# A state-space mixer's per-batch tables on GpSimd: real and imaginary parts side by side

### What does this kernel compute?

```python
lam_bar = jnp.exp(lam * dt)
b_bar = ((lam_bar - 1.0) / lam)[..., None] * b_mat
bu = jnp.einsum('blgp,gnp->blgn', u, b_bar)
...
_, states = lax.associative_scan(_linear_recurrence_combine, (a_seq, bu), axis=1)
y = jnp.real(jnp.einsum('blgn,gpn->blgp', states, c_mat))
```

### What does the change do?

Both tables get their real and imaginary parts next to each other within a pair, so that one instruction covers both: a product with the real factor, a product with the imaginary factor on the swapped operand (its sign folded in), and a sum. Each table takes three GpSimd instructions in place of six, each twice as wide. The operands in the new order are made once, ahead of the batches: `power_re`, `power_im`, `fine_pair` and `fine_cross` by VectorE, `c_cross` and `coarse_pair` by GpSimd. VectorE's and TensorE's reads of the tables follow the new order; ScalarE's two copies into a reading table become one. `powr`, `pow_t` and `fine` move into memory that the weights take later, and VectorE waits for the last reading table before it clears `sq_sum`.

```diff
-        read = sb("read", [P, 3, 2, PB, T + 1, GROUP], scope=s5)
-        read_t = sb("read_t", [P, PB, T, GROUP], scope=s5)
+        read = sb("read", [P, 3, PB, 2, T + 1, GROUP], scope=s5)
+        read_t = sb("read_t", [P, PB, 2, T, GROUP], scope=s5)
...
-        turn = sb("turn", [P, 2, 2, PB, CS], scope=s5)
-        turn_t = sb("turn_t", [P, 2, PB, TA, TA], scope=s5)
+        turn = sb("turn", [P, 2, PB, 2, CS], scope=s5)
+        turn_t = sb("turn_t", [P, PB, 2, TA, TA], scope=s5)
...
-                shape = [P, PB, TA, TA]
-                fr, fi = (fine[:, i, pr, 0:TA].unsqueeze(2).to_broadcast(shape) for i in range(2))
-                gr, gi = (coarse[:, i, pr, 0:TA].unsqueeze(3).to_broadcast(shape) for i in range(2))
-                tr, ti = (turn[:, b % 2, i, :, 0:TA * TA].rearrange("p r (a f) -> p r a f", f=TA) for i in range(2))
-                nc.gpsimd.tensor_tensor(tr, gr, fr, ALU.mult)
-                nc.gpsimd.tensor_tensor(turn_t[:, 0], gi, fi, ALU.mult)
-                nc.gpsimd.tensor_tensor(ti, gr, fi, ALU.mult)
-                step(nc.gpsimd.tensor_tensor(turn_t[:, 1], gi, fr, ALU.mult))
-                nc.gpsimd.tensor_tensor(tr, tr, turn_t[:, 0], ALU.subtract)
-                nc.gpsimd.tensor_tensor(ti, ti, turn_t[:, 1], ALU.add).then_inc(turn_ready, 1)
+                shape = [P, GB, TA, TA]
+                grid = turn[:, b % 2].rearrange("p r i c -> p (r i) c")[:, :, 0:TA * TA]
+                cross = turn_t[:].rearrange("p r i a f -> p (r i) a f")
+                f, f_cross = (tab[:, pr].rearrange("p r i f -> p (r i) f").unsqueeze(2).to_broadcast(shape) for tab in (fine_pair, fine_cross))
+                g_re, g_im = (coarse_pair[:, i, pr].rearrange("p r i a -> p (r i) a").unsqueeze(3).to_broadcast(shape) for i in range(2))
+                nc.gpsimd.tensor_tensor(grid.rearrange("p n (a f) -> p n a f", f=TA), g_re, f, ALU.mult)
+                step(nc.gpsimd.tensor_tensor(cross, g_im, f_cross, ALU.mult))
+                nc.gpsimd.tensor_tensor(grid, grid, cross.rearrange("p n a f -> p n (a f)"), ALU.add).then_inc(turn_ready, 1)
 
             def reads(b):
 
                 pr = slice(b * PB, (b + 1) * PB)
                 if b >= 3:
                     pool.wait_ge(y_ready, b - 2)
-                rr, ri = read[:, b % 3, 0], read[:, b % 3, 1]
-                cr = nat["c_re"][:, pr, :].unsqueeze(2)
-                ci = nat["neg_c_im"][:, pr, :].unsqueeze(2)
-                shape = [P, PB, T, GROUP]
-                lr = powr[:, 0, 1:T + 1, pr].rearrange("p t r -> p r t").unsqueeze(3).to_broadcast(shape)
-                li = powr[:, 1, 1:T + 1, pr].rearrange("p t r -> p r t").unsqueeze(3).to_broadcast(shape)
-                crb, cib = cr.to_broadcast(shape), ci.to_broadcast(shape)
-                nc.gpsimd.tensor_tensor(rr[:, :, 1:, :], crb, lr, ALU.mult)
-                step(nc.gpsimd.tensor_tensor(read_t[:], cib, li, ALU.mult))
-                nc.gpsimd.tensor_tensor(rr[:, :, 1:, :], rr[:, :, 1:, :], read_t[:], ALU.add)
-                step(nc.gpsimd.tensor_tensor(ri[:, :, 1:, :], cib, lr, ALU.mult))
-                step(nc.gpsimd.tensor_tensor(read_t[:], crb, li, ALU.mult))
-                nc.gpsimd.tensor_tensor(ri[:, :, 1:, :], ri[:, :, 1:, :], read_t[:], ALU.subtract).then_inc(read_ready, 1)
+                shape = [P, GB, T, GROUP]
+                table = read[:, b % 3].rearrange("p r i t q -> p (r i) t q")[:, :, 1:, :]
+                cross = read_t[:].rearrange("p r i t q -> p (r i) t q")
+                c, c_x = (tab[:, pr].rearrange("p r i q -> p (r i) q").unsqueeze(2).to_broadcast(shape) for tab in (c_pair, c_cross))
+                l_re, l_im = (tab[:, pr].rearrange("p r i t -> p (r i) t").unsqueeze(3).to_broadcast(shape) for tab in (power_re, power_im))
+                nc.gpsimd.tensor_tensor(table, c, l_re, ALU.mult)
+                step(nc.gpsimd.tensor_tensor(cross, c_x, l_im, ALU.mult))
+                flat_table = table.rearrange("p n t q -> p n (t q)")
+                nc.gpsimd.tensor_tensor(flat_table, flat_table, cross.rearrange("p n t q -> p n (t q)"), ALU.add).then_inc(read_ready, 1)
 
             pool.wait_ge(nat_copied, 4)
+            nc.gpsimd.tensor_copy(c_cross[:, :, 0], c_pair[:, :, 1])
+            step(nc.gpsimd.tensor_copy(c_cross[:, :, 1], c_pair[:, :, 0]))
             nc.gpsimd.memset(k_toep[:, 0], 0.0).then_inc(zeros_made, 1)
...
+            nc.gpsimd.tensor_copy(coarse_pair[:, 0], coarse[:, 0, :, 0:TA].unsqueeze(2).to_broadcast([P, PAIRS, 2, TA]))
+            step(nc.gpsimd.tensor_copy(coarse_pair[:, 1], coarse[:, 1, :, 0:TA].unsqueeze(2).to_broadcast([P, PAIRS, 2, TA])))
...
-            step(nc.vector.memset(pow_t[:, 0, 0, 0:1], 0.0))
-            nc.vector.memset(pow_t[:, 0, 0, 0:1], 0.0).then_inc(powers_ready, 1)
+            by_pair = powr[:, :, 1:, :].rearrange("p i t r -> p i r t")
+            nc.vector.tensor_copy(power_re[:], by_pair[:, 0].unsqueeze(2).to_broadcast([P, PAIRS, 2, T]))
+            nc.vector.tensor_copy(power_im[:, :, 0], by_pair[:, 1])
+            TS(power_im[:, :, 1], by_pair[:, 1], -1.0, None, ALU.mult).then_inc(powers_ready, 1)
...
-            nc.vector.memset(pow_t[:, 0, 0, 0:1], 0.0).then_inc(fine_ready, 1)
+            nc.vector.tensor_copy(fine_pair[:], fine[:, :, :, 0:TA].rearrange("p i r f -> p r i f"))
+            TS(fine_cross[:, :, 0], fine[:, 1, :, 0:TA], -1.0, None, ALU.mult)
+            nc.vector.tensor_copy(fine_cross[:, :, 1], fine[:, 0, :, 0:TA]).then_inc(fine_ready, 1)
...
-                tr, ti = (flat(turn[:, b % 2, i]).unsqueeze(1).to_broadcast([P, 2, PB * CS]) for i in range(2))
+                tr, ti = (turn[:, b % 2, :, i].unsqueeze(1).to_broadcast([P, 2, PB, CS]) for i in range(2))
...
-                TT(cross, v, ti, ALU.mult)
-                step(TT(v, v, tr, ALU.mult))
+                TT(zt[:], v4, ti, ALU.mult)
+                step(TT(v4, v4, tr, ALU.mult))
```

More of the change, by code:

```diff
@@ L114, in trunk @@
         raw = sb("raw", [P, 2, KB, 2 * P])
+        powers = ExitStack()
+        powr = sb("powr", [P, 2, T + 1, PAIRS], scope=powers)
+        pow_t = sb("pow_t", [P, 2, 4, PAIRS], scope=powers)
+        fine = sb("fine", [P, 2, PAIRS, TA + 1], scope=powers)
+        powers.close()
         w_high = sb("w_high", [P, 2, KB, P], F32R, align=STREAM_LINE)
@@ L148, in trunk @@
         table_t = sb("table_t", [P, 2, PAIRS, TA // 2], scope=early)
+        fine_cross = sb("fine_cross", [P, PAIRS, 2, TA], scope=early)
+        coarse_pair = sb("coarse_pair", [P, 2, PAIRS, 2, TA], scope=early)
         early.close()
@@ L192, in trunk @@
         u_state = sb("u_state", [P, GROUPS, C], scope=s5)
-        nat = {k: sb("nat_" + k, [P, PAIRS, GROUP], scope=s5) for k in ("b_re", "b_im", "c_re", "neg_c_im")}
+        nat = {k: sb("nat_" + k, [P, PAIRS, GROUP], scope=s5) for k in ("b_re", "b_im")}
+        c_pair = sb("c_pair", [P, PAIRS, 2, GROUP], scope=s5)
+        c_cross = sb("c_cross", [P, PAIRS, 2, GROUP], scope=s5)
+        power_re = sb("power_re", [P, PAIRS, 2, T], scope=s5)
+        power_im = sb("power_im", [P, PAIRS, 2, T], scope=s5)
+        fine_pair = sb("fine_pair", [P, PAIRS, 2, TA], scope=s5)
         bbar_pair = sb("bbar_pair", [P, 2, PAIRS, 2 * GROUP], scope=s5)
         lam_t = sb("lam_t", [P, len(LAM_NAMES), PAIRS], scope=s5)
-        powr = sb("powr", [P, 2, T + 1, PAIRS], scope=s5)
-        fine = sb("fine", [P, 2, PAIRS, TA + 1], scope=s5)
         coarse = sb("coarse", [P, 2, PAIRS, TA + 1], scope=s5)
-        pow_t = sb("pow_t", [P, 2, 4, PAIRS], scope=s5)
         s5.close()
@@ L639, in side @@
                 nc.scalar.copy(decay_row[:, b % 2, :, 1:], lam_t[:, 4, pr].unsqueeze(2).to_broadcast([P, PB, CS - 1]))
-                nc.scalar.copy(turn[:, b % 2, :, :, TA * TA], coarse[:, :, pr, TA]).then_inc(side_ready, 1)
+                nc.scalar.copy(turn[:, b % 2, :, :, TA * TA], coarse[:, :, pr, TA].rearrange("p i r -> p r i")).then_inc(side_ready, 1)
             def read_starts(b):
@@ L646, in read_starts @@
                     act.wait_ge(y_ready, b - 2)
-                nc.scalar.copy(read[:, b % 3, 0, :, 0, :], nat["c_re"][:, pr, :])
-                nc.scalar.copy(read[:, b % 3, 1, :, 0, :], nat["neg_c_im"][:, pr, :]).then_inc(starts_ready, 1)
+                nc.scalar.copy(read[:, b % 3].rearrange("p r i t q -> p (r i) t q")[:, :, 0, :],
+                               c_pair[:, pr].rearrange("p r i q -> p (r i) q")).then_inc(starts_ready, 1)
             def lags(b):
@@ L911, in natural @@
                 dve.wait_ge(nat_tr, i + 1)
-                TS(nat[k][:].rearrange("p r q -> p q r"),
+                dst = nat[k][:] if i < 2 else c_pair[:, :, i - 2]
+                TS(dst.rearrange("p r q -> p q r"),
                    banks[:, 4 + i % 2, 0:GROUP * PAIRS].rearrange("p (q r) -> p q r", q=GROUP), sign, None, ALU.mult).then_inc(nat_copied, 1)
@@ L998, in _ @@
             wi = lam_t[:, 3].unsqueeze(2).to_broadcast([P, PAIRS, GROUP])
```

(10 more changed lines are left out.)

### What does the profiler show before the change?

The page is one execution under the profiler, slowest core; times in us unless marked ns, Lnnn a source line. Parts: engine busy times, 40 slices in busy tenths (PEclk is TensorE's granted clock), DMA queues, the critical chain, the costliest instruction groups (busy, mean ns, idle before and its releaser), DMA issues.

```text
span 1215.6 us, 20049 instructions
## 1 busy us (share of the span) xinstructions
PE 1149.1 (95%) x8147; PEld 1027.3 (85%) x8147; DVE 566.5 (47%) x833; ACT 410.0 (34%) x698; POOL 199.9 (16%) x181
## 2 busy tenths in 40 slices
PE   4488889999999999999999989999999999999997
PEld 4376789999999999999999866668888888888886
DVE  5788743554344333334444345545443433444443
ACT  5723222332222222223332355543332322323332
POOL 3989700002111211100000000000211112110000
PEclk9997679999999999999999999989999999999999
DMA  7224332232223232222223311113233332323222
GB/s 133 73 61 104 85 88 93 82 105 70 90 84 104 69 103 88 76 70 95 95 89 110 110 48 36 36 35 104 76 97 104 104 95 79 102 74 95 95 96 90
DMA packets 119384, 104.58 MB, mean 86 GB/s; under 512 B 21868, under 2 KB 117216, under 8 KB 119008
## 3 DMA queue, kind: packets, MB, share of 16 engines
q1 hardware_dynamic: 108968, 99.58, 26.9%
q10 hardware_dynamic: 10368, 4.33, 1.5%
HBM read 98.11 MB, written 5.24 MB: 85 GB/s over the span
## 4 chain that ended last, share of the span: by engine, by line
issue 43%; PE 43%; POOL 6%; DVE 4%; ACT 1%; DMA 1%; SPq 0%; ACTq 0%; POOLq 0%; DVEq 0%
PE banks L1267 39%; POOL gate L551 2%; PE banks L1384 1%; PE banks L1379 1%; DMA raw_c_re<-in_ssm_c_re 1%; ACT u_row L608 1%; POOL read L513 0%; POOL read L508 0%; POOL read L510 0%; POOL read_t L512 0%; POOL read L511 0%; POOL read_t L509 0%; POOL turn L494 0%; PE banks L1341 0%; PE banks L1328 0%
## 5 line engine op out<-in xcount | busy, mean ns | idle before, releaser
L573 ACT CAST w_high<-raw 128x1024 fp32r<-128x1024 f32 x188 | 197.1, 1049 | 587.2 <-PE banks L1267 587.2
L872 DVE TENSOR_TENSOR w_low<-raw,w_high 128x1024 fp32r<-128x1024 f32 x188 | 230.6, 1227 | 215.2 <-ACT w_high L573 215.0
L1267 PE MATMUL banks<-x_high,w_high 128*128 128x512 f32 (+2 forms) x1184 | 321.8, 324 | 1.0 <-DVE x_low L1082 1.0
L1267 PE MATMUL banks<-x_high,w_low 128*128 128x512 f32 (+2 forms) x1184 | 319.5, 323 | 0.0
L1267 PE MATMUL banks<-x_low,w_high 128*128 128x512 f32 (+2 forms) x1184 | 318.3, 322 | 0.0
L1267 PEld LDWEIGHTS banks<-x_high,w_high 128*128 128x128 f32 x1184 | 199.8, 190 | 19.6 <-issue 2.0
L1267 PEld LDWEIGHTS banks<-x_low,w_high 128*128 128x128 f32 x1184 | 199.6, 189 | 16.2
L1267 PEld LDWEIGHTS banks<-x_high,w_low 128*128 128x128 f32 x1184 | 198.8, 189 | 16.5
L551 POOL TENSOR_TENSOR gate<-gate,rstd_row 128x528 f32<-128x528 f32 (+1 forms) x44 | 79.2, 1800 | 391.5 <-ACT gate L752 391.5
L1267 PE MATMUL banks<-a_high,w_high 128*128 128x256 f32 (+2 forms) x528 | 140.4, 320 | 0.0
L1267 PE MATMUL banks<-a_high,w_low 128*128 128x256 f32 (+2 forms) x528 | 140.2, 320 | 0.0
(11 more groups left out here) (268 smaller groups left out, 1227.4 us busy)
## 6 DMA issues: line engine op xcount, KB each, us to landing
raw<-in_ffn_w_gate SPq DMA_DIRECT2D x22, 1024.0 KB, 5.3
raw<-in_ffn_w_up SPq DMA_DIRECT2D x22, 1024.0 KB, 5.3
raw<-in_ffn_w_down SPq DMA_DIRECT2D x16, 768.0 KB, 4.3
raw<-in_ffn_w_down SPq DMA_DIRECT2D x16, 640.0 KB, 4.1
raw<-in_attn_w_qkv SPq DMA_DIRECT2D x6, 1024.0 KB, 5.0
raw<-in_ssm_w_glu_b SPq DMA_DIRECT2D x4, 1024.0 KB, 5.1
raw<-in_ssm_w_glu_a SPq DMA_DIRECT2D x4, 1024.0 KB, 5.5
k_toep<-k_dram SPq DMA_DIRECT2D x64, 64.0 KB, 2.2
```

Source lines behind the costliest of these rows:

```text
L573: nc.scalar.copy(w_high[:, j], raw[:, slot, :, j * P:(j + 1) * P]).then_inc(w_rounded, 1)
L872: nc.vector.tensor_tensor(w_low[:, j], raw[:, slot, :, j * P:(j + 1) * P], w_high[:, j], ALU.subtract).then_inc(w_split, 1)
L1267: ins = nc.tensor.matmul(banks[:, bank + h, b0:b0 + cn], w[:, j, k, :], xx[:, first_k + k, c0 + base:c0 + base + cn], start=start and k == ...
```

### What were the times without the change?

| what | before |
|---|---|
| median of three runs | 1217.22 us |
| profiled execution, its own time | 1218.4 us |
| its span | 1215.6 us |
| TensorE busy | 1149.1 us (95%) |
| VectorE busy | 566.5 us (47%) |
| GpSimd busy | 199.9 us (16%) |
| busy tenths of the first six of 40 slices, VectorE | 5 7 8 8 7 4 |
| the same, GpSimd | 3 9 8 9 7 0 |
| granted TensorE clock in them, tenths | 9 9 9 7 6 7 |

### What was predicted before the run?

A ring of GpSimd and VectorE was taken to set the pace in the mixer's batches, TensorE close behind. 1217 + 9 (holds) + 3 (preparation) = 1229 us, between 1214 and 1239.

### Faster or slower?

Run time went up by 0.69%.

The changed kernel takes 1225.18 us (median of four runs, 1224.08 to 1225.67) against 1216.16 us before (four runs, 1213.07 to 1218.24): a ratio of 1.0069, with a 95% interval of 1.0055 to 1.0083. It is slower by 9.0 us. The profiled execution has a span of 1222.7 us.

A forecast was written before the change was run, and what follows sets the result against it.

The forecast's parts named there:

- The main cause: Mixer's batches: twice as long GpSimd instructions hold VectorE's three SBUF instructions longer; about 1.5 us per batch beyond slack, +9 us.
- GpSimd's saving: Mixer's batches: six fewer instructions save GpSimd some 0.8 us per batch, at most 6 us, lost in waiting for states.
- fixed 130 ns per instruction: GpSimd in the batches: 256 to 512 elements takes 645 to 1158 ns, so about 130 ns of each is fixed.
- The step that failed: Ahead of the batches: VectorE's six wide copies, about 2.5 us, and fine angles held a little more; +3 us.
- The way to the other side: Batches: holds fall into VectorE's slack, GpSimd alone keeps pace; 1214 us, or 1211 with preparation hidden; chance of faster 0.12.
- the ring: Mixer's batches: GpSimd and VectorE together set the pace, with TensorE close behind; GpSimd works almost without a gap.

### Why the prediction came out as it did

**The main cause, as forecast.** The kernel became 9.0 us slower because GpSimd's instructions, twice as wide, hold VectorE twice as long at each meeting on SBUF. In the trace of the changed kernel VectorE's second injection sum takes 2.47 us in place of 1.28, its first 1.62 in place of 0.84 and the rest of the rounded outputs 1.85 in place of 1.11, though none of the three was edited. With the new layout and its preparation kept and only the wide GpSimd instructions issued in halves, the kernel took 1216.66 us, as before the change (ratio 1.0002, 0.9988 to 1.0015). With one operand of those three VectorE instructions taken from PSUM, wide and narrow differed by 3.2 us in place of 9.0.

**How much of the hold reached the end.** The forecast was 2 to 2.5 us more per batch on VectorE and about 1.5 us of it beyond the slack, over six batches: 9 us. Measured were 2.7 us more on the three instructions, and 80.3 us from the first to the seventh batch's states against 71.4, which is 8.9 us or 1.5 per batch. The rest went into VectorE's waits for TensorE, which were its slack: ahead of the states they fell from 5.6 us in all to none, and ahead of the injection's products of the later batches from 2.1 us to none. That the size came out so close is in part luck: the 1.5 us had been set and not worked out, and the measured 1.5 is a mean of 0.7 us in the first two steps from batch to batch and 1.9 us in the four after them.

**The rule of the port.** One of two engines holds the other for a whole instruction: a VectorE sum issued at 115.55 us in the changed kernel waited for a GpSimd product that ended at 117.40, and that product had waited for the VectorE sum before it. The Trainium skill, "SBUF — State Buffer", section "Who interferes with whom", states that a VectorE instruction with two SBUF inputs contends with a GpSimd instruction that reads SBUF; the same page's section "Summary: rules for kernel authors" states that of two such the second to issue is blocked until the first finishes. The traces agree: with both inputs in SBUF the sums took 1.62 and 2.47 us. By "Who interferes with whom" a VectorE instruction with at most one SBUF input, outside the 2-port perf modes, doesn't contend; with one input from PSUM the sums took 0.69 and 0.68 us beside the same wide GpSimd instructions.

**GpSimd's saving.** The forecast was 0.8 us less of GpSimd per batch, lost because GpSimd then waits for the states. The saving was larger, and it was lost all the same. With an operand of the three VectorE instructions from PSUM, and so without their holds, GpSimd's twelve narrow instructions of a batch took 10.9 us from the first one's start to the last one's end and the six wide ones 9.6 us, 1.3 us less. The forecast's fixed 130 ns per instruction had come from means that contain holds: 1158 ns for 512 elements, where the unheld ones took 1.10 us. In the changed kernel GpSimd sat idle 18.9 us before its turning tables, against 4.3 us. Where the holds were taken away from both, the saving was worth 1.7 us over six batches (69.1 against 70.8 us, one trace each), not the 6 us that the forecast named as its most: VectorE's wait ahead of the states was then ended by TensorE's outputs, for 8.8 us in all with the wide instructions and 10.5 with the narrow ones. The whole kernel was no faster for it (1214.93 us wide, 1211.77 narrow).

**The step that failed: the preparation was set too high.** The sum had 3 us for VectorE's six new copies and for longer holds of the fine angles. The copies alone, put into the kernel before, cost 1.8 us by the medians with an interval that reaches zero, and moved the end of the preparation by 1.7 us in the trace. The changed kernel with its wide instructions in halves, which has the whole preparation, stood 0.5 us above the kernel before. The longer holds there cost nothing in sum: the fine angles took 10.8 us both before and after, though the longest instruction among them took 2.33 us in place of 1.60. With 1.7 in place of 3 and 8.9 for the batches, the sum would be 1216.2 + 10.6 = 1226.8 us, 1.6 us too much. That much and more is given back at the last batch: the seventh batch's states came 11.3 us later than before, the eighth's 8.7 us (168.70 against 160.04). Ahead of the eighth's states VectorE waits for ScalarE's first rounded weights, 8.6 us before and 6.5 us in the changed kernel, which comes there later. That was read from the two traces and not tried alone.

**The way to the other side.** The forecast's strongest rival was that the holds would fall into VectorE's slack, for 1214 us. They did so for 1.2 us of the 2.7 per batch, and not for the rest, so GpSimd didn't keep the pace alone.

### What carries over to other kernels?

Where two engines take turns on a port by whole instructions, the width of one engine's instruction is the other's waiting time: before fewer and wider instructions are put on GpSimd, look in the timeline at what VectorE does beside them with both operands in SBUF. If GpSimd's instructions are to stay wide, an operand in PSUM takes the VectorE instruction out of the contest (0.69 us beside them), though the run that showed it read a bank with other numbers, so what it costs to bring the right operand there isn't in its time; if not, halves cost little here (1216.66 us against 1216.18). A saving on the engine that sets the pace is worth only the distance to the next one in the ring: here, with the holds gone, GpSimd's 1.3 us per batch were worth 1.7 us over six batches in the traces.

### What did the runs show of the hardware that had not been expected?

GpSimd's time wasn't quite as expected from the narrow instructions: unheld, a product of 1024 elements took 1.93 us and one of 512 took 1.07 to 1.11 us, while the sum in place took 2.36 us for 1024 in the reading table, 0.43 us more than the product. In the turning table the same kind of sum of 512 elements took 1.18 us against 1.07. Why the sum into the reading table is so much dearer was not tried.

The holds had cost time even before the change: with one operand of three VectorE instructions per batch from PSUM, the kernel before came down by 4.4 us by the medians (1216.18 to 1211.77; by the interval of the ratio 3.5 to 7.8 us).
